# Other order of the first loads, products and convolution chunks; spread selection and final squares on VectorE

**Profile.** The page is one execution under the profiler, slowest core; times in us unless marked ns, Lnnn a source line. Parts: engine busy times, 40 slices in busy tenths (PEclk is TensorE's granted clock), DMA queues, the critical chain, the costliest instruction groups (busy, mean ns, idle before and its releaser), DMA issues.

```text
span 2224.7 us, 31407 instructions
## 1 busy us (share of the span) xinstructions
PE 2097.2 (94%) x12694; PEld 1377.9 (62%) x12694; DVE 502.6 (23%) x902; ACT 422.6 (19%) x553; POOL 522.5 (23%) x232
## 2 busy tenths in 40 slices
PE   6999999999999999999998999999999999989985
PEld 5878888878888888888887333344444434434442
DVE  5051202210010101024113222222222222222224
ACT  4221111222221222222223111100011111110003
POOL 2444444344444444444432000000000000000000
PEclk9999999999999999999999999999999999999998
DMA  5323333223322332325336899999999999999994
GB/s 214 96 93 95 95 94 99 90 85 97 101 95 94 95 100 97 94 94 218 128 124 254 343 418 419 418 419 419 418 419 418 419 418 416 419 418 418 418 417 199
DMA packets 94753, 544.44 MB, mean 245 GB/s; under 512 B 11696, under 2 KB 12720, under 8 KB 43056
## 3 DMA queue, kind: packets, MB, share of 16 engines
q1 hardware_dynamic: 90144, 531.67, 61.5%
q0 software_dynamic: 2304, 8.39, 1.0%
q10 hardware_dynamic: 2192, 2.75, 0.4%
HBM read 542.77 MB, written 8.39 MB: 248 GB/s over the span
## 4 chain that ended last, share of the span: by engine, by line
PE 73%; DMA 16%; issue 4%; SPq 2%; DVE 2%; POOL 2%; ACT 1%; DVEq 0%; POOLq 0%; ACTq 0%
PE ps L876 18%; DMA ring<-in_expert_w_dram 16%; PE ps L722 13%; PE ps L724 13%; PE ps L723 13%; PE ps L970 3%; PE ps L680 3%; PE ps L681 3%; PE ps L682 3%; PE ps L971 3%; SPq L300 2%; POOL wl L387 1%; PE ps L801 1%; PE ps L911 1%; DMA xnat<-in_x_dram 0%
## 5 line engine op out<-in xcount | busy, mean ns | idle before, releaser
L387 POOL TENSOR_TENSOR wl<-raw,wh 128x1024 fp32r<-128x1024 f32 x206 | 498.6, 2421 | 686.8 <-ACT wh L467 497.9
L876 PE MATMUL ps<-ring,xg 128*32 128x512 f32 (+1 forms) x4096 | 469.0, 595 | 47.8 <-DMA ring<-in_expert_w_dram 38.5
L722 PE MATMUL ps<-xh,wh 128*128 128x512 f32 x1024 | 399.5, 390 | 5.3 <-POOL wl L387 2.8
L723 PE MATMUL ps<-xl,wh 128*128 128x512 f32 x1024 | 398.8, 389 | 0.0
L724 PE MATMUL ps<-xh,wl 128*128 128x512 f32 x1024 | 398.8, 389 | 0.0
L876 PEld LDWEIGHTS ps<-ring,xg 128*32 128x32 f32 x4096 | 182.2, 110 | 281.9 <-issue 227.9
L467 ACT ACTIVATE wh<-raw 128x1024 fp32r<-128x1024 f32 x160 | 169.7, 1061 | 673.3 <-PE ps L724 673.3
L876 PE MATMUL ps<-ring,ht 128*32 128x512 f32 (+1 forms) x2048 | 232.5, 595 | 17.9 <-DVE ht L1428 12.5
L722 PEld LDWEIGHTS ps<-xh,wh 128*128 128x128 f32 x1024 | 192.6, 188 | 46.2 <-POOL wl L387 3.2
L404 POOL DMA_INDIRECT xgn<-rows,idx x16 | 16.0, 999 | 871.0 <-DVE idx L1334 793.1
L723 PEld LDWEIGHTS ps<-xl,wh 128*128 128x128 f32 x1024 | 192.6, 188 | 40.0
(11 more groups left out here) (247 smaller groups left out, 1698.1 us busy)
## 6 DMA issues: line engine op xcount, KB each, us to landing
ring<-in_expert_w_dram SPq DMA_DIRECT2D x384, 1024.0 KB, 27.0
raw<-in_mixer_w_dram SPq DMA_DIRECT2D x208, 512.0 KB, 3.5
xnat<-in_x_dram SPq DMA_DIRECT2D x4, 1024.0 KB, 11.9
h<-in_x_dram SPq DMA_DIRECT2D x4, 1024.0 KB, 6.3
out_dram<-h SPq DMA_DIRECT2D x8, 512.0 KB, 4.9
rows<-hg SPq DMA_DIRECT2D x3, 1024.0 KB, 8.2
g1bc<-in_norm_g_dram SPq DMA_DIRECT2D x1, 1024.0 KB, 8.5
g2bc<-in_norm_g_dram SPq DMA_DIRECT2D x1, 1024.0 KB, 9.8
```

What stands on the lines that cost most here:

```text
L387: nc.gpsimd.tensor_tensor(low, raw[:, c], high.bitcast(F32), ALU.subtract).then_inc(lo_done, 1)
L722: nc.tensor.matmul(o, whi, ah[:, k], start=(k == 0), stop=False)
L723: nc.tensor.matmul(o, whi, al[:, k], start=False, stop=False)
L876: last = nc.tensor.matmul(ps[tile, bank], lhs[:, tile], w, start=first, stop=end, skip_group_check=True)
```

**Old kernel.**

| what | number |
|---|---|
| PE busy | 2097.2 us (94%) |
| DVE, ACT, POOL busy | 502.6, 422.6, 522.5 us |
| chain that ended last | PE 73%, DMA 16%, issue 4% |
| granted PE clock | 0.9 or more in 39 of 40 slices, 0.8 in the last |
| moved in slices of 55.6 us: 20th to 25th | 128, 124, 254, 343, 418, 419 GB/s |
| moved in the slices after that, the last left out | 416 to 419 GB/s |
| `ring` chunks, issue to landing | 384 x 1 MB, median 27.0 us |
| PE L722 (first of three mixer products), x1024 | 399.5 us busy, 5.3 us idle before it, 2.8 of them behind POOL `wl` L387 |
| `out` stores | 8 x 512 KB, median 4.9 us to landing |

**Computes.**

```python
def hybrid_mixer(xn, ...):
    proj = xn @ w_in                                  # 2048 x 9216
    c_pre, b_post, xa, z, gates = split(proj)
    y_a = b_post * causal_conv3(c_pre * xa)           # width 1024
    u, v = split(gelu(z)); v = layernorm(v)
    y_b = u * (tril(sgu_w) @ v + sgu_b)               # per chunk of 128 tokens
    merged = sum(sigmoid(gates + b_gate) * (branches @ w_branch))
    return merged @ w_out

def hier_moe(xn, ...):
    g_idx = argmax(xn @ router_g + router_g_b)        # 1 of 4 groups
    top_w, top_i = top_k(softmax(e_logits[g_idx]), 2) # 2 of its 8 experts
    h = silu(xb @ w_gate[e]) * (xb @ w_up[e])         # 2048 -> 512
    return weighted_sum_by_token(h @ w_down[e])       # 512 -> 2048

h = x + hybrid_mixer(rmsnorm(x))
h = h + hier_moe(rmsnorm(h))
return rmsnorm(h, final_g)
```

**Change tried.** At the start the loads of the first two weight chunks are issued right behind row tile 0, ahead of row tiles 1 to 3; ACT splits them ahead of turning tile 0; PE runs eight filler products and interleaves turning and early products in a new order; DVE's norm of a row tile has one operation less, and its low parts come in another order. At the passage from `v` to the convolution ACT splits one chunk ahead of the root and its table loads, and the convolution's split loop is unrolled. `spread` is computed by DVE from the codes, ahead of `self_`, and no longer copied by ACT. The slot weights of the first pair are computed ahead of the wait for the pairs' order, and the filler products behind that order are 6, not 16. At the end DVE computes the last two of 16 squares and all eight scalings, and stores go in the order of tiles.

```diff
@@ sync
             for m in range(NT):
                 sp.dma_start(xnat[:, m], x_v[:, m]).then_inc(x_in[m], 16)
                 if m == 0:
                     sp.dma_start(g1bc[:], ...).then_inc(g1_in, 16)
+                    for s in range(2):
+                        chunk(s, s)
-            for s in range(RAW_SLOTS):
+            for s in range(2, RAW_SLOTS):
                 chunk(s, s)
...
-                m, half, by_act, n = STORES[k]
-                sp.wait_ge(out_scaled if by_act else out_ready, n)
+                m, half = divmod(k, 2)
+                sp.wait_ge(out_ready, k + 1)
@@ scalar
-            for m in range(NT):
-                act.wait_ge(x_in[m], 16)
-                square(m, xnat[:, m], sumsq, m + 1, sqdump0)
-                if m == NT - 1:
-                    early_hi(2)
-                root(slice(m, m + 1), m + 1)
-                if m == NT - 1:
-                    early_hi(3)
...
-                if m >= 1:
-                    turned(m - 1)
-                if m == 2:
-                    early_hi(0)
-                    early_hi(1)
+            row_squares(0)
+            row_root(0)
+            early_hi(0)
+            early_hi(1)
+            turned(0)
+            row_squares(1)
+            row_root(1)
+            row_squares(2)
+            row_squares(3)
+            row_root(2)
+            turned(1)
+            early_hi(2)
+            early_hi(3)
+            row_root(3)
...
+            turned(2)
             turned(NT - 1)
...
+            hi(Q_CONV, 2)
             root(slice(0, NT), NT + 1)
             preload(ACT.Gelu_apprx_tanh, 3)
-            with act.Fori(0, WB) as i:
-                for c in range(3 * KC):
-                    hi_at(i, Q_CONV, 3 * KC, 2 + c)
+            for c in range(1, 3 * KC):
+                hi(Q_CONV, 2 + c)
+            for c in range(3 * KC):
+                hi(Q_CONV + 3 * KC, 2 + c)
...
-            def spread_rows(u):
-                act.wait_ge(sel_ready, u + 1)
-                nc.scalar.activation(spread[:]..., self_[:]..., ACT.Copy).then_inc(spread_ready, 1)
-            spread_rows(0)
-            act.wait_ge(seltr_done, 1)
-            spread_rows(1)
             gathered(0, 0)
...
-                if u + 2 < PAIRS:
-                    act.wait_ge(seltr_done, u + 2)
-                    spread_rows(u + 2)
...
-            last_squares(NT + NT // 2, DX * NT)
+            last_squares(NT + NT // 2, ACT_SQUARES)
...
-            act.wait_ge(norm_ready, 1)
-            for k, (m, half) in enumerate(((0, 0), (0, 1), (1, 0))):
...
-                nc.scalar.activation(h[:, m, cols], h[:, m, cols], ACT.Copy, scale=rstd[:, m:m + 1]).then_inc(out_scaled, 1)
@@ tensor
             turn_tile(0)
+            pe.wait_ge(constb_ready, 1)
+            keep_running(8)
+            early_products(0, 0, 2)
             turn_tile(1)
-            early_products(0, 0, 2)
             turn_tile(2)
+            early_products(1, 0, 2)
             early_products(0, 2, 4)
+            early_products(1, 2, 4)
             turn_tile(3)
-            for m in range(1, NT):
-                early_products(m)
+            early_products(2)
+            early_products(3)
...
                     keep_running(6)
                     order_pairs()
-                    keep_running(16)
+                    keep_running(6)
                     pe.wait_ge(first_wc, 1)
@@ vector
-                link(nc.vector.tensor_tensor(rvar[:, m], rstd[:, m], rstd[:, m], ALU.mult))
-                link(nc.vector.tensor_tensor(rvar[:, m], rvar[:, m], var[:, m], ALU.mult))
+                link(nc.vector.tensor_scalar(rvar[:, one], rstd[:, one], rstd[:, one], var[:, one], ALU.mult, ALU.mult))
...
+            row_norm(0)
+            turned_low(0)
+            row_norm(1)
+            row_norm(2)
+            turned_low(1)
+            row_norm(3)
+            turned_low(2)
             turned_low(NT - 1)
@@ select()
+                for n in range(NT):
+                    last = nc.vector.tensor_tensor(spread[:, n]..., iota_1[:]..., pc[:, n]..., ALU.is_equal)
+                last.then_inc(spread_ready, 1)
                 nc.vector.tensor_tensor(self_[:]..., iota_1[:]..., pc[:]..., ALU.is_equal).then_inc(sel_ready, 1)
...
+            slot_weights()
+            first_weights()
             dve.wait_ge(order_done, 1)
...
-            slot_weights()
-            first_weights()
             take_selection(0, 0)
             select_pair(1)
@@ the end on vector
-            nc.vector.tensor_tensor(h[:, 0], h[:, 0], fgbc[:], ALU.mult).then_inc(out_gained, 1)
-            nc.vector.tensor_tensor(h[:, 1, 0:D // 2], ..., fgbc[:, 0:D // 2], ALU.mult).then_inc(out_gained, 1)
-            dve.wait_ge(last_sq, DX * NT)
+            for k in range(ACT_SQUARES, DX * NT):
+                c, m = divmod(k, NT)
+                hs = h[:, m, c * CB:(c + 1) * CB]
+                end_link(nc.vector.scalar_tensor_tensor(out=sl[:], in0=hs, scalar=1.0, in1=hs, op0=ALU.mult, op1=ALU.mult,
+                                                        accum_out=ssq[:, m, c:c + 1]))
+            dve.wait_ge(last_sq, ACT_SQUARES)
             end_link(nc.vector.tensor_reduce(sumsq[:].unsqueeze(2), ssq[:], AX, ALU.add))
             norm(slice(0, NT), NT, NT + 3, end_link)
-            for m, half in ((1, 1), (2, 0), (2, 1), (3, 0), (3, 1)):
...
+            for m in range(NT):
+                for half in range(2):
+                    cols = slice(half * D // 2, (half + 1) * D // 2)
+                    nc.vector.scalar_tensor_tensor(out=h[:, m, cols], in0=h[:, m, cols], scalar=rstd[:, m:m + 1],
+                                                   in1=fgbc[:, cols], op0=ALU.mult, op1=ALU.mult).then_inc(out_ready, 1)
```

More of the change, by code:

```diff
@@ L262, in hybrid_block @@
         idx_ready, tokens_done, first_wc = sem("idx_ready"), sem("tokens_done"), sem("first_wc")
-        last_sq, again_sq, norm_ready, out_scaled = sem("last_sq"), sem("again_sq"), sem("norm_ready"), sem("out_scaled")
-        out_gained = sem("out_gained")
+        last_sq, again_sq = sem("last_sq"), sem("again_sq")
         dve_step = sem("dve_step")
@@ L273, in hybrid_block @@
         N_SMALL = 5
-        STORES = ((0, 0, 1, 1), (1, 1, 0, 1), (0, 1, 1, 2), (2, 0, 0, 2), (1, 0, 1, 3), (2, 1, 0, 3), (3, 0, 0, 4), (3, 1, 0, 5))
+        DVE_SQUARES = 2
+        ACT_SQUARES = DB * NT - DVE_SQUARES
         ROWS_OUT = 16 * (DB - 1 + NT)
@@ L278, in _, with chunk @@
         def _(sp):
+            def chunk(q, s):
+                sp.dma_start(raw[:, s], mixer_w[bass.ds(q, 1)].rearrange("o p f -> (o p) f")).then_inc(raw_in[s], 16)
             for m in range(NT):
@@ L282, in _ @@
                     sp.dma_start(g1bc[:], norm1_g.partition_broadcast(P).rearrange("p o d -> p (o d)")).then_inc(g1_in, 16)
-            def chunk(q, s):
-                sp.dma_start(raw[:, s], mixer_w[bass.ds(q, 1)].rearrange("o p f -> (o p) f")).then_inc(raw_in[s], 16)
-            for s in range(RAW_SLOTS):
+                    for s in range(2):
+                        chunk(s, s)
+            for s in range(2, RAW_SLOTS):
                 chunk(s, s)
@@ L475, in _, with row_squares, row_root @@
             preload(ACT.Sqrt, 1)
-            for m in range(NT):
+            def row_squares(m):
                 act.wait_ge(x_in[m], 16)
                 square(m, xnat[:, m], sumsq, m + 1, sqdump0)
-                if m == NT - 1:
-                    early_hi(2)
+            def row_root(m):
                 root(slice(m, m + 1), m + 1)
-                if m == NT - 1:
-                    early_hi(3)
[L484 to L489, removed]
-                if m >= 1:
-                    turned(m - 1)
-                if m == 2:
-                    early_hi(0)
-                    early_hi(1)
+            row_squares(0)
[12 more added lines that the diff above has]
+            row_root(3)
+            act.dma_start(bgate[:], b_gate).then_inc(small_in, 16)
+            act.dma_start(convw[:], conv_w).then_inc(small_in, 16)
+            act.dma_start(lng[:], ln_v_g.partition_broadcast(P).rearrange("p o d -> p (o d)")).then_inc(small_in, 16)
+            act.dma_start(lnb[:], ln_v_b.partition_broadcast(P).rearrange("p o d -> p (o d)")).then_inc(small_in, 16)
+            act.dma_start(sgub[:], sgu_b.partition_broadcast(P).rearrange("p o g t -> p (o g) t")).then_inc(small_in, 16)
+            turned(2)
             turned(NT - 1)
@@ L583, in gathered @@
                                          ).then_inc(xg_done, 1)
-            def spread_rows(u):
-                act.wait_ge(sel_ready, u + 1)
-                nc.scalar.activation(spread[:].rearrange("p n (e i) -> p n e i", e=QUEUES),
-                                     self_[:].rearrange("p n (i e) -> p n e i", e=QUEUES), ACT.Copy).then_inc(spread_ready, 1)
             def silu(u, p):
@@ L640, in _ @@
                     with act.If(i < n_over):
-                        act.wait_ge(seltr_done, i + PAIRS)
```

(69 more changed lines are left out.)

**Predicted.** PE bounds until about 1204 us, then expert-stream loads, then scaling and stores. Start 4, convolution chunks 1.5, middle 3.5 and end 1.5 sum to 10.5 us, giving 2216 us, 2211 to 2222 in 8 of 10 cases.

**After the run.** New time over old: 0.9935, so faster.

The changed kernel takes 2212.23 us (median of 4 runs, 2211.98 to 2213.5), the kernel before 2227.16 us in the same comparison. The ratio is 0.9935, with a 95% interval of 0.9923 to 0.9947: about 14.5 us less.

A forecast was written before the change was run, and what follows sets the result against it.

The forecast's parts named there:

- four terms: The summed gains: start 4 us, first convolution chunks 1.5, middle 3.5 and end 1.5, together 10.5 us.
- the first convolution chunks: At the convolution's start: PE idles 5.3 us in all, 2.8 behind wl; 1.5 us counted as gain.
- the term for the middle: Router to first expert pair: spread on DVE frees ACT's copy, and weights come ahead of the order; 3 to 4 us.
- weights' order: Before the first expert pair: weights ahead of the order save up to 1.3 us, if gathered rows have landed.
- The start: Before 39.70 us: early weight chunks let first products of tiles 0 and 1 fill PE's waits; 4 us counted.
- the strongest way to the other side: Row tiles 2.6 us later, DVE slower beside POOL, token list delayed, last scaling 2 us later: 2229 us; slower 0.02.
- ACT's copy of the turned rows: Before the first expert product: the copy to xg waits behind pair 1's 1.06 us spread; could start at about 1225.
- The feared wait for the gathered rows: Before the first expert pair: the weights' gain of up to 1.3 us holds only if gathered rows have landed.
- the token list: Before the first expert pair, within the 2229 us counter-case: spread on DVE delays the token list; no separate size.
- The stream in between: Expert stream, load-bound at about 418 GB/s: starts as much earlier as PE's first expert products free its slots.
- The end: Tail: eight DVE scalings take 9.7 us against 6.07, but start about 2 us sooner, as do stores; 1.5 us gain.
- The feared last scaling that comes late and no faster stores: Tail, within the 2229 us counter-case: the last scaling ends 2 us later and stores are no faster.

**Why the prediction was right, and where its sum was too small.**

The forecast was 2216 us, faster, within 2211 to 2222 us; the time is 2212.23 us. Direction, path and range were right. Its sum of 10.5 us was 3.6 us short of the 14.1 us between the two spans. One of its four terms was clearly mis-sized, the first convolution chunks; the term for the middle was right to within what the clock scatters.

**The main cause.** More than half of the gain comes from the mixer's start and its passage to the convolution, where PE sets the end. With these two put back and the rest of the change kept, the kernel took 2220.56 us instead of 2212.23 us, and its span was 8.0 us longer, of 14.1. The rest is the passage to the first expert pair and the end. Put back one at a time, spread, weights' order and end lengthened the span by 3.2, 1.7 and 1.4 us. With the 8.0 us this makes 14.3 us, close to the whole, but partly by luck: in the first two of these runs the start, which is equal to the changed kernel's, happened to be 1.5 and 1.1 us quicker, and their first expert group slower. The intervals of the three ratios overlap that of the changed kernel, so the small terms rest on the stages of the timelines.

**The start (forecast 4 us, measured 4.5).** The forecast said that early chunks let the first products of tiles 0 and 1 fill PE's waits. The chunk split that waits for the end of the early products moved from 52.33 to 47.79 us. The early chunks are only the condition: with the loads alone reordered that split came 3.0 us later than before, because row tiles 1 to 3 land behind the chunks. That delay is one step of what the forecast called the strongest way to the other side, and the order of the work outweighs it. The forecast took DVE's norm of a row tile only for one operation less. In the kernel before, its three operations with two tensor inputs of 128x1 took 0.96, 2.31 and 2.11 us for tile 3 while POOL subtracted; the two with one tensor input that replace them take 0.27 and 0.21 us. That form alone gained 0.9 to 1.2 us in the old order; taken out of the changed kernel it cost 0.4 us, which is within the scatter of the start. So the order of work on the engines is the larger part of the 4.5 us, by exclusion: no run has it alone. The Trainium skill, page "SBUF — State Buffer", section "Who interferes with whom", says that a DVE instruction with two SBUF inputs contends with a GpSimd instruction that reads SBUF, and that one with a single SBUF input, outside the two-port modes, does not. The traces agree: put back in the changed kernel, the operations with tensor inputs took 1.63 and 1.01 us beside POOL, the one with scalar inputs takes 0.27 us.

**The first convolution chunks (forecast 1.5 us, measured 4.5): the mis-sized term.** The forecast read PE's 5.3 us of idle time as standing at these chunks and counted 1.5 us of it. Only 2.8 us stand there, one wait for POOL's `wl`, and the whole of it goes, since ACT splits the chunk before it stops for the root; the other 2.5 us are elsewhere and stayed. What the forecast put at nothing is the price behind the wait: the granted clock was 0.83 between 130 and 140 us where the wait was, with products 0.43 us apart (1.2 GHz) instead of 0.23 (2.4 GHz); without the wait it stayed at 1.00. With ACT's split put back behind the root, and nothing else, PE began the causal products 4.5 us later (weight load at 384.33 instead of 379.80). In the difference of the two profiled spans, before and after, 1.6 us of this does not show, because the changed kernel's execution had one more slow stretch of the clock near 1174 us. The Trainium skill, page "TensorE: Matmul & The Clock Gate", section "What's actually happening", calls the slow state the default, from which activity releases the engine; the trace agrees in so far as the clock fell after PE's wait and not without it.

**The middle (forecast 3 to 4 us, measured 4.8 in this pair): right, and the excess is the clock.** From the start of the router's fillers to the third group of expert products it took 35.16 us before and 30.39 us after. The forecast named ACT's copy of the turned rows, which stood behind `spread` of the next pair; with `spread` back on ACT that copy began 2.8 us later. It named the weights' order with up to 1.3 us; put back, it cost 1.5 us. Together the copy begins 22.5 us behind the fillers before and 18.5 us after, 4.0 us less. The feared wait for the gathered rows did not come: PE's turn was released by DVE's selection in the traces of both kernels, and the token list was not late (10.9 us behind the fillers against 11.1). The rest is the clock: the first expert group took 4.41 us after and 5.26 us before. Such groups took between 4.41 and 6.51 us in the runs, with the same work, and in the five executions with the new middle the whole stretch took 30.4 to 31.5 us, against 35.2 to 35.5 us in the three with the old one. That the number of filler products behind the pairs' order fell from 16 to 6 was not tested by itself; before, the 16 ended at 1220.63, 1.1 us ahead of the product that waited for DVE, so they delayed nothing there.

**The stream in between.** The forecast said that the load-bound expert stream starts as much earlier as PE frees its slots, and it does: 12.2 us earlier at the third expert group, 12.3 us at the last adds.

**The end (forecast 1.5 us, measured 1.8).** Eight scalings on DVE take 9.66 us instead of 6.07 for five, yet the end comes sooner, because the stores bind: from first store to end it is 12.1 us with either form, and the first store starts 1.8 us sooner behind the last adds (9.3 us against 11.2). Before, two products of `h` with the gain stood on DVE ahead of the last sum and held it until 2209.74 us, although ACT's last square was done at 2208.74. With this end put back, and nothing else, it was 23.3 us from the last adds to the end instead of 21.4. The feared last scaling that comes late and no faster stores did not happen.

**What to carry to other kernels.**

Where one engine sets the end, count a wait with what the clock costs behind it: here 2.8 us of idle PE cost 4.5 us. A copy that the critical engine needs should not stand in a queue behind work for the next unit, even if that work is cheap: moving a 1.06 us copy from ACT to DVE let the next copy begin 2.8 us sooner. And an early load pays only together with an order of work that uses it: alone it delayed the other loads and cost 3.0 us at the end of the start. Before a difference of 1 to 2 us between two executions is put down to a change, look whether they already differ in a stage that the change does not touch.

**What the runs showed of the hardware.**

- PE's clock is granted differently to the same work from run to run. Each group of 32 router products with 36 columns is followed by full products; around 1174 us, after such a group, the changed kernel ran eight of them about 0.43 us apart (granted clock 0.83 between 1170 and 1180 us), while the kernel with the old end, equal up to there, ran at 1.00 and began its fillers at 1196.21 instead of 1197.72. PE was busy all the time in both. The stretch from the causal products to the fillers, which no run changed, took 816.3 to 816.4 us in seven of the ten profiled executions and 817.9 us in the other three: 1.6 us, as much as the smallest terms studied here.
- The start scatters as much. The chunk split behind the early products came at 46.27, 46.65, 47.56, 47.79 and 47.82 us in five kernels that are equal up to there.

These are the stretches from 1170 to 1180 us of the changed kernel and of the one with the old end (busy time of PE, PEld, DVE, ACT, POOL, then granted clock, DMA share, GB/s).

```profile
1170.00:1180.00 10.00, 10.00 (x55) 8.69 (x54) 0.30 (x1) 1.06 (x1) 2.35 (x1) 0.83 0.07 30
```

```profile
1170.00:1180.00 10.00, 10.00 (x62) 8.86 (x61) 0.31 (x1) 1.32 (x2) 2.35 (x1) 1.00 0.05 20
```

- An operation on 128x1 elements can take 2.31 us on DVE: with two tensor inputs it took 0.16 us when POOL was idle and 0.90 to 2.31 us when POOL subtracted.
